# One ring of nine slots for raw weights and their low halves, in a streaming-encoder block on 8 cores

## The edit

`raw` and `w_lo` become two names of the same nine slots: VectorE writes the low half over the raw piece, and `w_lo_late` lies over `raw_late` in the same way. A slot is then free once TensorE has used the piece. The room taken is the same (nine slots of 4 KB a partition). The sync engine starts nine transfers at the start instead of eight, and one piece further ahead in each tick. The first piece in a late slot, AT_LATE, becomes 189 where it was 185.

```diff
-RAW, SPLIT, LEAD = 5, 4, 3
+SLOTS, SPLIT, LEAD = 9, 4, 3
...
-LATE_RAW = 5
+LATE_SLOTS = 5
 X_FREE = AT["own", len(GROUPS) - 1, MID - 1] + 1
-AT_LATE = (X_FREE + LEAD + RAW) // RAW * RAW
+AT_LATE = -(-(X_FREE + SLOTS - 1) // SLOTS) * SLOTS
...
-        raw = sb("raw", [P, RAW, COLS])
+        w_at = place[0]
+        raw = sb("raw", [P, SLOTS, COLS])
         w_hi = sb("w_hi", [P, SPLIT, COLS], F32R)
-        w_lo = sb("w_lo", [P, SPLIT, COLS], F32R)
...
+        w_lo = sb("w_lo", [P, SLOTS, COLS], F32R, where=[w_at])
+        w_lo_late = sb("w_lo_late", [P, LATE_SLOTS, COLS], F32R, where=[x_at])
...
+        def lo_piece(g):
+
+            slot = raw_use(g)[0]
+            return w_lo[:, slot] if slot < SLOTS else w_lo_late[:, slot - SLOTS]
...
-            nc.vector.tensor_tensor(w_lo[:, g % SPLIT, part], raw_piece(g)[:, part], w_hi[:, g % SPLIT, part].bitcast(F32),
+            nc.vector.tensor_tensor(lo_piece(g)[:, part], raw_piece(g)[:, part], w_hi[:, g % SPLIT, part].bitcast(F32),
                                     ALU.subtract).then_inc(lo_ready, 1)
...
             def load_w(g):
-                if g >= AT_LATE + LATE_RAW:
-                    sp.wait_ge(lo_ready, g - LATE_RAW - RAW + 1)
+                if g >= AT_LATE + LATE_SLOTS:
+                    sp.wait_ge(piece_used, g - LATE_SLOTS - SLOTS + 1)
                 elif g >= AT_LATE:
                     sp.wait_ge(piece_used, X_FREE)
-                elif g >= RAW:
-                    sp.wait_ge(lo_ready, g - RAW + 1)
+                elif g >= SLOTS:
+                    sp.wait_ge(piece_used, g - SLOTS + 1)
...
+            loaded = SLOTS
+
             def tick(g):
-                first = g + LEAD + RAW + (LATE_RAW if g > X_FREE else 0)
-                extra = LATE_RAW if g == X_FREE else 0
-                for n in range(first, min(first + extra + 1, PIECES)):
+                nonlocal loaded
+                end = g + SLOTS + 1 + (LATE_SLOTS if g + SLOTS >= AT_LATE else 0)
+                for n in range(loaded, min(end, PIECES)):
                     load_w(n)
-
-            for g in range(LEAD + RAW):
+                loaded = max(loaded, end)
+
+            for g in range(SLOTS):
                 load_w(g)
```

More of the change, by code:

```diff
@@ L501, in build @@
         here = [x_at]
-        raw_late = sb("raw_late", [P, LATE_RAW, COLS], where=here)
+        raw_late = sb("raw_late", [P, LATE_SLOTS, COLS], where=here)
         assert here[0] <= x_at + half_tokens
@@ L551, in build @@
         x_start_ready = sem("x_start_ready")
-        raw_ready = [sem(f"raw_ready{s}") for s in range(RAW + LATE_RAW)]
+        raw_ready = [sem(f"raw_ready{s}") for s in range(SLOTS + LATE_SLOTS)]
         x_landed = [sem(f"x_landed{kt}") for kt in range(KT)]
@@ L620, in raw_use @@
         def raw_use(g):
-            use, slot = divmod(g, RAW)
+            use, slot = divmod(g, SLOTS)
             if g >= AT_LATE:
-                turn, place = divmod(g - AT_LATE, LATE_RAW + RAW)
-                use, slot = (turn, RAW + place) if place < LATE_RAW else (AT_LATE // RAW + turn, place - LATE_RAW)
+                turn, place = divmod(g - AT_LATE, LATE_SLOTS + SLOTS)
+                use, slot = (turn, SLOTS + place) if place < LATE_SLOTS else (AT_LATE // SLOTS + turn, place - LATE_SLOTS)
             return slot, use
@@ L630, in raw_piece @@
             slot = raw_use(g)[0]
-            return raw[:, slot] if slot < RAW else raw_late[:, slot - RAW]
+            return raw[:, slot] if slot < SLOTS else raw_late[:, slot - SLOTS]
+        def lo_piece(g):
+            slot = raw_use(g)[0]
+            return w_lo[:, slot] if slot < SLOTS else w_lo_late[:, slot - SLOTS]
         def wait_raw(eng, g):
@@ L657, in split_first_lo @@
             dve.wait_ge(first_hi_ready, i + 1)
-            nc.vector.tensor_tensor(w_lo[:, 0, cols], raw_piece(0)[:, cols], w_hi[:, 0, cols].bitcast(F32),
+            nc.vector.tensor_tensor(lo_piece(0)[:, cols], raw_piece(0)[:, cols], w_hi[:, 0, cols].bitcast(F32),
                                     ALU.subtract).then_inc(first_lo_ready, 1)
@@ L804, in wide @@
                 cols = slice(kk * HALF, (kk + 1) * HALF)
-                return w_hi[:, g % SPLIT, cols], w_lo[:, g % SPLIT, cols]
+                return w_hi[:, g % SPLIT, cols], lo_piece(g)[:, cols]
             def own(n, o, g):
@@ L826, in first_piece @@
                         products(ps[:, V_BANKS[t], cols], (x_hi[:, 0, TOKENS[t]], x_lo[:, 0, TOKENS[t]]),
-                                 (w_hi[:, 0, cols], w_lo[:, 0, cols]), i < 2, False, shared=True)
+                                 (w_hi[:, 0, cols], lo_piece(0)[:, cols]), i < 2, False, shared=True)
             def v_first(p, g):
@@ L853, in kv_b @@
                         mm = products(KVB[:, which * B_KEYS:(which + 1) * B_KEYS],
-                                      (w_hi[:, g % SPLIT, cols], w_lo[:, g % SPLIT, cols]),
+                                      (w_hi[:, g % SPLIT, cols], lo_piece(g)[:, cols]),
                                       (x_hi[:, kt, B_FROM:], x_lo[:, kt, B_FROM:]), kt == 0 and which == 0,
@@ L871, in kv @@
                     kt, cols = k * KV_KT + kk, slice(kk * P, (kk + 1) * P)
-                    for n, (w, x) in enumerate(((w_hi, x_hi), (w_hi, x_lo), (w_lo, x_hi))):
+                    high, low = w_hi[:, g % SPLIT, cols], lo_piece(g)[:, cols]
+                    for n, (w, x) in enumerate(((high, x_hi), (high, x_lo), (low, x_hi))):
                         for h in range(2):
-                            mm = nc.tensor.matmul(ps[:, KV_BANK + h, :HALF_CTX], w[:, g % SPLIT, cols],
+                            mm = nc.tensor.matmul(ps[:, KV_BANK + h, :HALF_CTX], w,
                                                   x[:, kt, h * HALF_CTX:(h + 1) * HALF_CTX],
@@ L1097, in _ @@
                     mm = products(ps[:, Y_BANKS[r], :width], (mix_hi[:, kt], mix_lo[:, kt]),
-                                  (w_hi[:, g % SPLIT, cols], w_lo[:, g % SPLIT, cols]), kt == 0, kt == KT - 1)
+                                  (w_hi[:, g % SPLIT, cols], lo_piece(g)[:, cols]), kt == 0, kt == KT - 1)
                 mm.then_inc(piece_used, 1)
```

## The computation

```python
def reference(x, norm_gain, w_in, rel_bias_a, t5_bias, sinks_b, w_branch_a, w_branch_b, w_out, final_gain):
    h = rmsnorm(x, norm_gain)
    proj = h @ w_in                                  # 2048 x 9472
    q_a, k_a, v_a, z_a, q_b, k_b, v_b, z_b, g_a, g_b = jnp.split(proj, ..., axis=-1)
    att_a = chunked_relbias_attention(q_a, k_a, v_a, rel_bias_a)     # own chunk and 8 before
    u_a = (jax.nn.silu(z_a) * att_a) @ w_branch_a
    att_b = sliding_window_sink_gqa(q_b, k_b, v_b, t5_bias, sinks_b)
    u_b = (jax.nn.silu(z_b) * att_b) @ w_branch_b
    mixed = jax.nn.sigmoid(g_a) * u_a + jax.nn.sigmoid(g_b) * u_b
    x = x + mixed @ w_out
    return rmsnorm(x, final_gain)
```

## The kernel as it stood

| | before |
|---|---|
| measured, median of 3 runs | 578.07 us (577.93 to 578.16) |
| profiled execution, its own time | 577.99 us |
| its span, core 0, the slowest | 576.2 us |
| spans of the 8 cores | 566.6 to 576.2 us |
| TensorE matmul (PE) busy | 556.4 us, 97% |
| VectorE (DVE) busy | 427.8 us, 74% |
| ScalarE (ACT) busy | 376.2 us, 65% |
| moved by DMA | 134.83 MB, mean 234 GB/s |

### Profiler output for the unedited kernel

How to read it: one execution, slowest core, us unless ns; L and a number is a source line. 1 busy time by engine, 2 the same in 40 slices (tenths; PEclk the granted TensorE clock), 3 DMA queues, 4 the chain that set the end, 5 groups by cost and what they waited for, 6 DMA issues and landing times.

```text
span 576.2 us, 8017 instructions; the slowest of 8 cores (566.6 to 576.2 us)
## 1 busy us (share of the span) xinstructions
PE 556.4 (97%) x3089; PEld 495.1 (86%) x3089; DVE 427.8 (74%) x508; ACT 376.2 (65%) x493; POOL 38.0 (7%) x25
## 2 busy tenths in 40 slices
PE   9999999999999999999989999999999999889994
PEld 8788889989988899899879998999889788868884
DVE  3998476867778977767867777667776577599995
ACT  5857336786569658567655667556856475657784
POOL 0655300000000000000000000000000000000012
PEclk9999999999999999999999999999999999889998
DMA  7997448778677686876855688798888976999992
GB/s 214 331 298 220 131 142 230 205 235 260 170 213 222 196 234 185 263 230 202 232 158 168 198 255 265 217 279 265 238 272 240 303 220 205 292 323 303 334 336 76
DMA packets 38790, 134.83 MB, mean 234 GB/s; under 512 B 4576, under 2 KB 5216, under 8 KB 38624
## 3 DMA queue, kind: packets, MB, share of 16 engines
q1 hardware_dynamic: 37024, 128.54, 73.5%
q10 hardware_dynamic: 1728, 5.78, 3.7%
HBM read 133.25 MB, written 1.05 MB: 233 GB/s over the span
## 4 chain that ended last, share of the span: by engine, by line
PE 77%; DMA 7%; ACT 6%; DVE 5%; issue 3%; SPq 0%; ACTq 0%; DVEq 0%
PE ps L874 28%; PE ps L798 15%; PE ps L799 14%; PE ps L800 14%; DMA raw<-weights_in 4%; DVE w_lo L671 3%; DMA raw_late<-weights_in 3%; ACT w_hi L666 3%; PE ps L965 1%; PE ps L1011 1%; PE ps L986 1%; ACT probs L1219 1%; PE ps L938 1%; PE ps L1019 0%; PE ps L1027 0%
## 5 line engine op out<-in xcount | busy, mean ns | idle before, releaser
L671 DVE TENSOR_TENSOR w_lo<-raw,w_hi 128x1024 fp32r<-128x1024 f32 (+1 forms) x205 | 251.0, 1245 | 76.0 <-ACT w_hi L666 73.0
L666 ACT ACTIVATE w_hi<-raw 128x1024 fp32r<-128x1024 f32 (+1 forms) x205 | 212.9, 1054 | 102.0 <-PE ps L874 39.5
L798 PE MATMUL ps<-w_hi,x_hi 128*128 128x512 f32 (+1 forms) x341 | 135.1, 396 | 4.8 <-DVE w_lo L671 2.4
L799 PE MATMUL ps<-w_lo,x_hi 128*128 128x512 f32 (+1 forms) x341 | 132.4, 388 | 0.0
L800 PE MATMUL ps<-w_hi,x_lo 128*128 128x512 f32 (+1 forms) x341 | 132.2, 388 | 0.0
L874 PE MATMUL ps<-x_hi,w_hi 128*128 128x320 f32 x384 | 88.9, 313 | 2.3 <-DVE w_lo L671 2.3
L874 PE MATMUL ps<-x_lo,w_hi 128*128 128x320 f32 x384 | 88.1, 311 | 0.0
L874 PE MATMUL ps<-x_hi,w_lo 128*128 128x320 f32 x384 | 88.1, 311 | 0.0
L798 PEld LDWEIGHTS ps<-w_hi,x_hi 128*128 128x128 f32 x341 | 64.4, 189 | 19.5 <-DVE w_lo L671 5.2
L800 PEld LDWEIGHTS ps<-w_hi,x_lo 128*128 128x128 f32 x341 | 64.2, 188 | 13.6
L799 PEld LDWEIGHTS ps<-w_lo,x_hi 128*128 128x128 f32 x341 | 64.5, 189 | 11.1
(11 more groups left out here) (150 smaller groups left out, 627.7 us busy)
## 6 DMA issues: line engine op xcount, KB each, us to landing
raw<-weights_in SPq DMA_DIRECT2D x204, 512.0 KB, 6.3
raw_late<-weights_in SPq DMA_DIRECT2D x23, 512.0 KB, 10.1
x_land<-x_t_in SPq DMA_DIRECT2D x15, 320.0 KB, 9.3
bias_a<-place_a_in ACTq DMA_DIRECT2D x7, 640.0 KB, 7.9
residual<-x_own_in SPq DMA_DIRECT2D x1, 1024.0 KB, 8.9
bias_a<-place_a_in SPq DMA_DIRECT2D x1, 640.0 KB, 7.6
bias_b<-place_b_in SPq DMA_DIRECT2D x1, 512.0 KB, 9.4
bias_b<-place_b_in ACTq DMA_DIRECT2D x1, 512.0 KB, 7.1
```

What stands on the lines that cost most here:

```text
L666: nc.scalar.activation(w_hi[:, g % SPLIT, part], raw_piece(g)[:, part], ACT.Copy).then_inc(hi_ready, 1)
L671: nc.vector.tensor_tensor(w_lo[:, g % SPLIT, part], raw_piece(g)[:, part], w_hi[:, g % SPLIT, part].bitcast(F32), ALU.subtract).then_inc(l ...
L798: nc.tensor.matmul(out_ap, s_hi, m_hi, start=first, stop=False, skip_group_check=shared)
L799: nc.tensor.matmul(out_ap, s_hi, m_lo, start=False, stop=False, skip_group_check=shared)
```

## Forecast, written ahead of the run

TensorE, its matmuls busy 97% of the span, was taken as the bound. 1.8 us of stall, about 1 us of slow matmuls and about 0.7 us of short waits gave 3.5 us, so 574.6 us, 8 in 10 between 572.0 and 577.2.

## Measured

New time over old: 0.9899, so faster.

| | before | after |
|---|---|---|
| measured | 578.12 us (577.93 to 579.36, 4 runs) | 572.24 us (571.55 to 572.29, 4 runs) |
| ratio, 95% interval | | 0.9899 [0.9883, 0.9916] |
| span of the slowest core | 576.2 us (core 0) | 570.4 us (core 5) |
| spans of the 8 cores | 566.6 to 576.2 us | 566.7 to 570.4 us |

A forecast was written before the change was run, and what follows sets the result against it.

The forecast's parts named there:

- Each transfer starts earlier, by at least one split: Weight transfers: piece g waits for piece g - 9 itself, so each starts earlier by at least 1.07 + 1.24 us.
- The gap at piece 185: At X_FREE piece 185 waits until piece 180 is used; DMA engines stand still about 4.5 us; the change closes it.
- 1.8 us of stall: TensorE's longest wait on a low half, taken to be the one at piece 185: 1.8 us won.
- 1 us of the 1.8 us of slow matmuls: The 48 matmuls after piece 185's split take 8.85 us, elsewhere 7.04; about 1 of these 1.8 us won.
- About 0.7 us from the rest of the short waits for low halves: TensorE's remaining short waits for weights, 3.2 us in all: about 0.7 us of them won.
- The softmax might take back part of the gain at the slow matmuls: Softmax of the last pair, covered by the 48 matmuls after piece 185's split, may take back the rest of 1.8 us.
- The way to the other side: More weight transfers at once delay bias and token transfers, TensorE waits for softmax: 579.5 us; slower by over 0.2%, chance 0.06.

The follow-up runs named there:

- the last: Kernel after, unchanged, run beside the kernel after with the gap put back and the kernel before, on a second chip: 571.6 and 572.3 us.
- the two later ones: Follow-up comparisons on two other chips, each beside the unchanged kernel before: it took 575.8 us (median) on one, 576.0 us on the other.

## Review

### Why the prediction was right, and where its size was off

The forecast was 574.6 us, 3.5 us faster; measured were 572.24 us, 5.9 us faster. The direction was right, and the time lay 0.24 us inside the range. The main cause of the gain is the moment at which the transfers of the weight pieces (512 KB each) start: with every transfer of the kernel after held back to its old moment, and the low half still written in place, the gain was gone (575.7 us beside 575.8, ratio 1.0002 [0.9985, 1.0019]). The memory layout only permits the earlier start.

- **Each transfer starts earlier, by at least one split (the writing of a piece's high and low half, 2.3 us).** Right: before, a transfer of pieces 9 to 184 started 2.4 us or more, on average 3.9 us, after TensorE was done with the piece nine before it; after, it started at once (0.03 us).
- **The gap at piece 185** (its transfer, the first into a late slot, had to wait until piece 180 was used, about four pieces late), **sized at 1.8 us of stall and 1 us of the 1.8 us of slow matmuls behind it.** The mechanism was right. On core 0 pieces 182 to 185 took 15.9 us before and 12.3 after, 3.6 us less, so the stall and all 1.8 us of the slow matmuls came back. But four of the eight cores lost 0.2 us or nothing there: with the gap put back into the kernel after, pieces 181 to 184 gave 6.6 us of cover, which leaves 4.3 us for the transfer. In the time of the slowest core, closing the gap alone in the old kernel brought 1.5 us (574.3 beside 575.8, ratio 0.9973), in the new layout with the late starts kept 0.6 us (575.1 beside 575.7), and on top of the early starts some 2.1 us (572.0 beside 574.1, few executions).
- **About 0.7 us from the rest of the short waits for low halves.** This is the term that was mis-sized. These waits themselves fell from 3.2 to 1.4 us on core 0 (0.9 us of it in the first 30 us). The larger loss was not booked as such a wait. On core 0 pieces 96 to 101 fell from 29.8 to 26.6 us and pieces 161 to 181 from 42.2 to 40.6: 4.8 us together. ScalarE stood idle for 2.32 us, until 286.3 us, before the split of piece 98, which TensorE used 14 us later. The softmax stages behind that split came late: TensorE stood 0.69 us before one of them where it stood none after, and waited 2.15 us instead of 1.45 for a sigmoid. A stretch at half clock followed (granted clock 0.67 from 300 to 305 us; 1.00 after). In the time of the slowest core, the early starts with the gap left in brought 1.9 us (574.1 beside 576.0).
- **The softmax might take back part of the gain at the slow matmuls.** It did not: TensorE's wait for the last gated heads, the next one, is 2.4 us in both kernels.
- **The way to the other side: more transfers under way, so bias and token transfers land later.** The token transfers did: over all cores their median went from 9.4 to 14.8 us. The transfers of `bias_a` on ScalarE's queue took 6.9 us where they took 7.8. TensorE did not wait more: from 95 us on it stood 6.0 to 6.1 us on every core, where it stood 6.6 to 10.1 us before. The Trainium skill (DMA: Bandwidth & Descriptors, Issuing engines are not separate DMA queues) says that transfers from all queues share the same 16 DMA engines and interleave. The longer token transfers fit that, and the bias transfers show that it need not hurt.

The sizes are not the same in every comparison. The kernel after took 572.2 us in the first comparison and 571.6 and 572.3 us in the last; the kernel before took 578.1 us in the first and some 576 us in the two later ones. The gain was 5.9 us in the first and about 4 us in the last; what makes the kernel before differ was not tested. That 4 us is near the 3.5 us of the forecast does not confirm its sum, whose terms for the slow matmuls and for the short waits were too small on core 0, while the gap cost other cores less than it said. Nor can the gain be split exactly: closing the gap measured 0.6, 1.5 and 2.1 us in three pairs of kernels, the early starts 1.9 us with the gap left in, and both together about 4 us on the same chip. The values of 1.9 and 2.1 us rest on five and two executions.

### What to carry to other kernels

Ask of a ring of buffers at which event a transfer may start, and not only how many slots there are: nine slots were the same memory before and after, and starting on the consumer's release of the slot instead of a split behind it (3.9 us earlier on average) took away losses of up to 3.6 us that differed from core to core at three places of the stream. ScalarE took its work in order here, and on such an engine a prefetch step that waits for data also blocks what stands behind it; look for its idle time before the split, not for TensorE's waits for weights. Where a ring is extended in the middle of a stream, let the first pieces after the switch take old slots until the new room is really free: the gap at the switch cost 0.6 to 2.1 us here.

### What the runs showed of the hardware

- Transfers of the same 512 KB, at the same place of the same kernel, took different times on different cores: piece 185 of the kernel before landed after 4.1 us on core 3 and 5.9 us on core 0, and piece 98 after 7.7 and 8.4 us. Time that depends on it differs from core to core, and the slowest of eight sets the metric.
- The start does so too: piece 19 was done between 84.7 and 90.4 us in the traces of all kernels, as the first parts of the weights landed sooner or later. After the change this sets the slowest core. Core 5 of the kernel after waited 2.9 us for the first low half (core 0: 0.3), and its granted clock was 0.68 from 10 to 15 us (core 0: 1.00):

```profile
PE ps L808 <- DVE w_lo L665: 2.9, 1, 2.9
```

- Pieces 186 to 227 took either 65.4 or 67.0 us after, by whether a half-clock stretch fell there: core 0, at 67.0, had a granted clock of 0.83 from 505 to 515 us, behind a window in which TensorE was busy 7.64 us of 10; core 2, at 65.4, stayed at 1.00 after a window of 7.71 us.
